# Mixture-of-experts block: a 32-row item size, plans two items ahead, and a new order of one item's matmuls

### What is the reference?

```python
# x: (1, 512, 1024) float32; 32 experts, top 4 of them for each token
h = rms_norm(x); proj = h @ w_in
...                                    # chunked attention, spatial gating, gated merge
x = x + merged @ w_out
h2 = rms_norm(x)
top_v, top_i = top_k(h2 @ router_w + router_b, 4); probs = softmax(top_v)
for each token and each of its 4 experts e:
    gate, up = split(h2 @ w_gate_up[e] + b_gate_up[e])     # 1024 -> 2 x 1024
    gate = minimum(gate, 7); up = clip(up, -7, 7)
    hh = (up + 1) * (gate * sigmoid(1.702 * gate))
    x += prob * (hh @ w_down[e] + b_down[e])               # 1024 -> 1024
```

### What does the change do?

Items with at most 32 tokens get a size of their own: 32 rows, four matmuls of 256 columns for each part of a chunk in place of two of 512, and one round of transposes and activation in place of two (its semaphores step by two, so that their counts stay the same). The plan is made two items ahead in place of one: it writes to its own PSUM columns and no longer waits for the results before it, and `plan_w` and `plan_i` hold one more stage. TensorE's order for item i becomes: the rest of chunks up to 5 with the plan of i+2 among them, the wait for the results of i-1, `turn_in` of i+1, chunks 6 and 7, round 0 of `turn`, chunk 0 of i+1, round 1 of `turn`, chunk 1 of i+1 (and 2, where i+1 has 32 or 64 rows), and the down chunks of i. The item left over is planned and turned in ahead in the same way. Each slot is now released through one of two counters, `up_used` and `down_used`.

```diff
-    SIZES = {64: [(64, 0)], 96: [(64, 0), (32, 512)], 128: [(128, 0)]}
-
-    ROUNDS = {64: [(0, 0, 256), (0, 256, 256)], 96: [(0, 0, 512), (1, 0, 256)], 128: [(0, 0, 512), (0, 512, 512)]}
+    SIZES = {32: [(32, 0)], 64: [(64, 0)], 96: [(64, 0), (32, 512)], 128: [(128, 0)]}
+
+    ROUNDS = {32: [(0, 0, 256)], 64: [(0, 0, 256), (0, 256, 256)], 96: [(0, 0, 512), (1, 0, 256)], 128: [(0, 0, 512), (0, 512, 512)]}
     EXTRA = S * TOPK // P - 1
+    LISTED = EXTRA + 2
...
             with eng.If(count < 65):
-                body(64)
+                with eng.If(count < 33):
+                    body(32)
+                with eng.Else():
+                    body(64)
+                eng.nop()
             with eng.Else():
                 with eng.If(count < 97):
                     body(96)
@@ -316,9 +324,16 @@
                     body(128)
                 eng.nop()
 
+        def per_round(size):
+
+            return 2 // len(ROUNDS[size])
+
+        def through_round(item, size, n_):
+            return item * 2 + per_round(size) * (n_ + 1)
+
         def turned_at(size, n_):
 
-            return (512 * n_, 512 * n_ + 256) if size == 64 else (0, 512)
+            return (512 * n_, 512 * n_ + 256) if size <= 64 else (0, 512)
...
+            gather(load(pool, N_AT + 2, S), 2)
             scatter(load(pool, N_AT, S), 0, first=True)
-            with pool.Fori(1, E - 1) as i:
-                n, nn = load(pool, i + N_AT, S), load(pool, i + (N_AT + 1), S)
-                gather(nn, i + 1)
+            with pool.Fori(1, E - 2) as i:
+                n, ahead = load(pool, i + N_AT, S), load(pool, i + (N_AT + 2), S)
+                gather(ahead, i + 2)
                 scatter(n, i)
 
             pool.wait_ge(routed, 1)
-            gather(rows_left(pool, 0), E)
-            scatter(load(pool, N_AT + E - 1, S), E - 1)
+            for b in range(2):
+                gather(rows_left(pool, b), E + b)
+                scatter(load(pool, N_AT + E - 2 + b, S), E - 2 + b)
             n_extra = load(pool, NX_AT, EXTRA)
             with pool.Fori(0, EXTRA) as b:
                 with pool.If(b < n_extra):
-                    n, nn = rows_left(pool, b), rows_left(pool, b + 1)
-                    gather(nn, b + (E + 1))
+                    n, ahead = rows_left(pool, b), rows_left(pool, b + 2)
+                    gather(ahead, b + (E + 2))
                     scatter(n, b + E)
...
             def shift_plan(base, at):
 
+                nc.vector.tensor_copy(plan_w[:, 4:6], plan_w[:, 2:4]).then_inc(dve_chain, 1)
+                nc.vector.tensor_copy(plan_i[:, 4:6], plan_i[:, 2:4]).then_inc(dve_chain, 1)
+                dve.wait_ge(dve_chain, base + at + 2)
                 nc.vector.tensor_copy(plan_w[:, 2:4], plan_w[:, 0:2]).then_inc(dve_chain, 1)
                 nc.vector.tensor_copy(plan_i[:, 2:4], plan_i[:, 0:2]).then_inc(dve_chain, 1)
-                dve.wait_ge(dve_chain, base + at + 2)
+                dve.wait_ge(dve_chain, base + (at + 4))
 
             def take_plan(item, first=False):
 
                 if not first:
                     dve.wait_ge(scattered, item * 32)
-                nc.vector.tensor_copy(plan_w[:, 4:6], plan_w[:, 2:4])
-                nc.vector.tensor_copy(plan_i[:, 4:6], plan_i[:, 2:4]).then_inc(plan_taken, 1)
+                nc.vector.tensor_copy(plan_w[:, 6:8], plan_w[:, 4:6])
+                nc.vector.tensor_copy(plan_i[:, 6:8], plan_i[:, 4:6]).then_inc(plan_taken, 1)
...
+            def start_item(i, base):
                 dve.wait_ge(plan_taken, i)
-                dve.wait_ge(plan_ready, i + 1)
+                dve.wait_ge(plan_ready, i + 2)
                 shift_plan(base, 0)
-                dve.wait_ge(gathered, i * 32 + 32)
+                dve.wait_ge(gathered, i * 32 + 2 * 32)
                 settle(dve)
-                by_rows(dve, nn, lambda size: plan(i + 1, size, i + 1, base, 2))
+
+            with dve.Fori(1, E - 2) as i:
+                base = i * STEP + B1
+                n, nn, ahead = (load(dve, i + (N_AT + k), S) for k in range(3))
+                start_item(i, base)
+                by_rows(dve, ahead, lambda size: plan(i + 2, size, i + 2, base, 4))
                 by_rows(dve, n, lift(i))
                 by_rows(dve, nn, turned_in(i + 1))
-                by_rows(dve, n, finish(i, i, base, 3))
+                by_rows(dve, n, finish(i, i, base, 5))
                 take_plan(i)
...
+            MORE = STEP + 1
+            base = (E - 2) * STEP + B1
+            for i in (E - 2, E - 1):
+                n = load(dve, N_AT + i, S)
+                start_item(i, base)
+                plan_extra(i + 2 - E, i + 2, base, 4)
+                by_rows(dve, n, lift(i))
+                by_rows(dve, load(dve, N_AT + i + 1, S) if i < E - 1 else rows_left(dve, 0), turned_in(i + 1))
+                by_rows(dve, n, finish(i, i, base, 6))
+                take_plan(i)
+                base = base + MORE
+            B2 = base
...
-                        last = mm(YD[:, VALS * n_:VALS * (n_ + 1)], onehot[:, n_, t, :], val_e[:, t, :], start=(t == 0),
+                        last = mm(found_at[:, VALS * n_:VALS * (n_ + 1)], onehot[:, n_, t, :], val_e[:, t, :], start=(t == 0),
...
+            EARLY = {32: 3, 64: 3, 96: 2, 128: 2}
+            MIDDLE = {32: 4, 64: 4, 96: 4, 128: 3}
+
+            def up_early(item):
+                return lambda size: up(item, list(range(1, EARLY[size])))(size)
+
+            def up_middle(item):
+                return lambda size: up(item, list(range(EARLY[size], MIDDLE[size])))(size)
+
+            def up_late(item):
+                return lambda size: up(item, list(range(MIDDLE[size], 6)))(size)
 
...
-            def turn(item):
+            def turn(item, rounds=(0, 1)):
 
                 def go(size):
-                    for n_, (blk, c0, w) in enumerate(ROUNDS[size]):
-                        o = SIZES[size][blk][1] + c0
-                        pe.wait_ge(gs_ready, item * 2 + (n_ + 1))
-                        pe.wait_ge(us_ready, item * 2 + (n_ + 1))
-                        if n_ and size != 64:
+                    pe.wait_ge(plan_ready, item + 3)
+                    for n_ in rounds[:len(ROUNDS[size])] if rounds[0] < len(ROUNDS[size]) else ():
+                        blk, c0, w = ROUNDS[size][n_]
+                        pe.wait_ge(gs_ready, through_round(item, size, n_))
+                        pe.wait_ge(us_ready, through_round(item, size, n_))
+                        if n_ and size > 64:
                             pe.wait_ge(turned_read, item * 2 + n_)
                         for at, src in zip(turned_at(size, n_), (gs, us)):
                             for c in range(0, w, P):
-                                pair = o + c // (2 * P) * 2 * P
+                                col = c0 + c
+                                pair = SIZES[size][blk][1] + col // (2 * P) * 2 * P
                                 last = nc.tensor.transpose(TT[:, at + c:at + c + P],
-                                                           every_other(src[:, pair:pair + 2 * P], c // P % 2), ident[:])
-                        last.then_inc(turned, 1)
+                                                           every_other(src[:, pair:pair + 2 * P], col // P % 2), ident[:])
+                        last.then_inc(turned, per_round(size))
                 return go
 
             def down(item):
 
                 def go(size):
+                    pe.wait_ge(xT_ready, item + 2)
...
             def item(i, n, nn):
 
-                by_rows(pe, n, up(i, [1]))
+                by_rows(pe, n, up_middle(i))
+                plan(i + 2)
+                by_rows(pe, n, up_late(i))
                 pe.wait_ge(y_ready, i)
-                plan(i + 1)
-                by_rows(pe, n, up(i, [2, 3, 4, 5, 6, 7]))
                 by_rows(pe, nn, turn_in(i + 1))
-                by_rows(pe, n, turn(i))
+                by_rows(pe, n, up(i, [6, 7]))
+                by_rows(pe, n, turn(i, [0]))
+
+                pe.wait_ge(gs_ready, i * 2 + 2)
+                pe.wait_ge(us_ready, i * 2 + 2)
                 by_rows(pe, nn, up(i + 1, [0]))
+                by_rows(pe, n, turn(i, [1]))
+                by_rows(pe, nn, up_early(i + 1))
                 by_rows(pe, n, down(i))
...
-            by_rows(pe, n, up(E - 1, [1]))
+            by_rows(pe, n, up_middle(E - 1))
+            plan(E + 1)
+            by_rows(pe, n, up_late(E - 1))
             pe.wait_ge(y_ready, E - 1)
-            plan(E)
-            by_rows(pe, n, lambda size: [step(size) for step in (
-                up(E - 1, [2, 3, 4, 5, 6, 7]), turn(E - 1), down(E - 1))])
+            by_rows(pe, rows_left(pe, 0), turn_in(E))
+            by_rows(pe, n, lambda size: [step(size) for step in (up(E - 1, [6, 7]), turn(E - 1), down(E - 1))])
             n_extra = load(pe, NX_AT, EXTRA)
             with pe.Fori(0, EXTRA) as b:
                 with pe.If(b < n_extra):
```

(88 more changed lines are left out.)

49 lines of the change are left out of this document (26 added, 23 removed).

### Where does the old version spend its time?

One profiled execution on the slowest core, in us unless ns is written; L12 is line 12 of the kernel. 1 busy time (PEld: TensorE's weight loads), 2 busy tenths in 40 slices (PEclk: granted clock), 3 DMA queues, 4 the chain that ended last, 5 costly groups with the idle time before them and its releaser, 6 DMA issues.

```text
span 1607.4 us, 24267 instructions
## 1 busy us (share of the span) xinstructions
PE 1404.7 (87%) x7992; PEld 703.1 (44%) x7993; DVE 484.4 (30%) x1346; ACT 237.7 (15%) x399; POOL 133.6 (8%) x142
## 2 busy tenths in 40 slices
PE   6999999997889899898999889979878886999965
PEld 5997666686233233333433323323322232443421
DVE  6734443343323222122222322232131122112221
ACT  3422564222010000000000000000000000000000
POOL 2000001000110111000011000100100100001010
PEclk9999999998899999999999999999998998999987
DMA  9330022264579998979788999999999999988770
GB/s 295 106 106 27 14 92 83 79 263 186 201 292 411 410 413 338 395 276 393 275 324 331 409 415 416 404 415 416 410 410 415 416 409 416 415 334 320 260 280 16
DMA packets 95754, 477.49 MB, mean 297 GB/s; under 512 B 8680, under 2 KB 33160, under 8 KB 45016
## 3 DMA queue, kind: packets, MB, share of 16 engines
q1 hardware_dynamic: 83168, 446.72, 69.4%
q0 software_dynamic: 11664, 29.51, 6.9%
q10 hardware_dynamic: 872, 0.57, 0.1%
HBM read 461.68 MB, written 15.09 MB: 297 GB/s over the span
## 4 chain that ended last, share of the span: by engine, by line
PE 55%; DMA 36%; DVE 4%; issue 3%; ACT 0%; DVEq 0%; SPq 0%; POOLq 0%; POOL 0%; ACTq 0%
DMA ring<-in_w_gate_up_dram 24%; PE PJ L1492 19%; PE SBK L1492 11%; DMA ring<-in_w_down_dram 9%; PE PJ L1280 9%; PE PJ L1323 7%; PE PJ L1332 3%; DMA work<-h_rows,plan_i 3%; PE TT L1530 2%; PE TT L1386 1%; PE SBK L1363 1%; PE TT L1373 1%; PE SBK L1476 1%; DVE work L1147 1%; DVE work L1149 0%
## 5 line engine op out<-in xcount | busy, mean ns | idle before, releaser
L1492 PE MATMUL PJ<-ring,work 128*64 128x512 f32 (+2 forms) x3264 | 640.0, 547 | 65.7 <-DMA ring<-in_w_gate_up_dram 56.2
L1492 PEld LDWEIGHTS PJ<-ring,work 128*64 128x64 f32 (+2 forms) x3264 | 213.7, 136 | 439.5 <-issue 361.9
L1492 PE MATMUL SBK<-ring,work 128*64 128x512 f32 (+2 forms) x1632 | 305.0, 531 | 4.7 <-DVE work L1156 4.6
L1492 PEld LDWEIGHTS SBK<-ring,work 128*64 128x64 f32 (+2 forms) x1632 | 108.6, 135 | 204.9 <-issue 184.7
L1118 DVE COPY work<-PJ 128x256 f32<-128x256 f32 (+1 forms) x66 | 29.4, 488 | 416.3 <-PE PJ L1492 416.3
L509 POOL DMA_INDIRECT out_dram<-work,plan_i x42 | 66.6, 1585 | 1007.7 <-issue 653.8
L724 ACT ACTIVATE work<-PJ 128x256 f32<-128x256 f32 (+1 forms) x66 | 25.4, 436 | 539.4 <-PE PJ L1492 539.4
L1045 DVE TENSOR_REDUCE plan_w<-SBK 128x2 f32<-128x6 f32 x34 | 5.6, 164 | 308.5 <-PE SBK L1465 308.5
L742 ACT ACTIVATE work<-SBK,plan_w 128x512 f32<-128x512 f32 (+2 forms) x42 | 27.7, 680 | 384.6 <-PE SBK L1492 384.6
L1530 PE MATMUL TT<-ident,work 128*128 128x128 f32 x332 | 57.3, 321 | 30.8 <-DVE work L1149 26.4
L1280 PE MATMUL PJ<-w_hi,hT_hi 128*128 128x256 f32 x256 | 73.5, 287 | 0.0
(11 more groups left out here) (226 smaller groups left out, 1245.3 us busy)
## 6 DMA issues: line engine op xcount, KB each, us to landing
ring<-in_w_gate_up_dram SPq DMA_DIRECT2D x264, 1024.0 KB, 7.3
ring<-in_w_down_dram SPq DMA_DIRECT2D x132, 1024.0 KB, 7.3
raw<-in_w_in_dram SPq DMA_DIRECT2D x18, 1024.0 KB, 10.0
raw<-in_w_out_dram SPq DMA_DIRECT2D x4, 1024.0 KB, 7.0
work<-in_x_dram SPq DMA_DIRECT2D x4, 512.0 KB, 5.2
raw<-in_w_branch_b_dram SPq DMA_DIRECT2D x2, 1024.0 KB, 5.2
work<-rel_rows POOLq DMA_DIRECT2D x8, 256.0 KB, 3.7
raw<-in_w_branch_a_dram SPq DMA_DIRECT2D x2, 1024.0 KB, 5.6
```

The costliest lines, as they stand in the source:

```text
L1492: ins = mm(dst[j * b:(j + 1) * b, off + col:off + col + n], lhs[:, off + c * P + j_in * b:off + c * P + (j_in + 1) * b], w[:, j * W + col: ...
```

### How long did it take before?

| what | value |
|---|---|
| median of 3 runs | 1608.14 us (1602.11 to 1608.66) |
| profiled execution, own time / span | 1609.12 us / 1607.4 us |
| PE, VectorE, ScalarE busy | 87%, 30%, 15% |
| granted TensorE clock, mean | 0.94 |
| read from HBM / written | 461.68 MB / 15.09 MB |
| weight chunks loaded into the ring | 264 up and 132 down, 1 MB each |
| results of items (L742), by form | 29 of 128x512, 9 of 128x256, 4 of 128x1024 |

### What did the forecast say?

After about 465 us the tighter of load and TensorE sets the pace. Savings of about 18 + 10 + 17 + 5 = 50 us, less 5 us for chunks awaited early, give 1563 us, range 1532 to 1592 us.

### Did it help?

Change in run time: +5.9%.

The changed kernel takes 1699.69 us (median of 4, 1698.06 to 1703.71) against 1606.11 us before (median of 4): a ratio of 1.0589, 95% interval 1.0557 to 1.0621. It is 94 us slower, and the forecast of 1563 us missed in sign.

A forecast was written before the change was run, and what follows sets the result against it.

The forecast's parts named there:

- waits removed: TensorE's gather (37.3 us) and VectorE (24.5 us) waits mostly go; about 18 us counted, from the TensorE-bound stretch, 640 to 925 us.
- smaller matmuls: Items of at most 32 tokens: perhaps five small, one or two where TensorE is the limit, 10 us.
- the last items: Tail from 1365 us: two 4 us pauses shrink and the 10 us before the last item nearly go, 17 us.
- Its one way to be slower: TensorE waits in order for early chunks, 2.5 us at each of a dozen places, plus longer VectorE plans: 1620 us; slower 0.06.
- half a chance that the last is small: Last item: if small, its halved matmuls save some 10 us more; half counted, 5 us.
- the stretch in which TensorE sets the pace: From 760 to 860 us, DMA share 0.84 and TensorE 92% busy, so TensorE savings show there.
- the waits for gathers: TensorE's waits for gathers of token rows from 465 us on, 37.3 us, mostly removed by planning two items ahead.
- the load-bound stretch: From 1060 to 1160 us the DMA share is 1.02, so nothing that TensorE saves shows there.
- the pause: Between 1552.53 and 1563.34 us the last item is planned and turned; these 10 us nearly go.

### Why was the prediction wrong?

**The main cause: VectorE needs 9.47 us for each of 14 empty passes of its last loop.** The changed kernel took 1699.69 us and was 94 us slower, where 45 us less had been forecast. With these inputs one item is left over, and the loop over such items has 15 passes on each engine. The change lengthened VectorE's code in this loop from about 201 to about 268 instructions and moved it. In the kernel before an empty pass takes 0.76 us. In the changed kernel it takes 9.47 us on average, in three waits; in one such pass they were 3.37 us after the jump back, 2.34 us between the loop's first and second instruction, and 3.78 us after the jump over the body. In the last 122 us an instruction queue moves 63 packets of code, and no weights or tokens are loaded. VectorE is done with its last item at 1564.4 us of the span, and 1564.4 + 14 x 9.47 = 1697.0 us, which is the span's end (1697.1 us). With one pass on VectorE in place of 15 the kernel took 1584.18 us; with 15 passes and the same loop moved by 20 no-operations, and the branches around them, that are jumped over, 1589.01 us. The same cuts on TensorE left the tail (1699.78 us with one pass, 1694.14 us with shorter code).

**The step that failed: the cost of passes that do nothing was put at nothing.** The forecast's sum had terms for waits removed, for smaller matmuls and for the last items, but none for VectorE's walk through the loop over items left over; the runs put it at 14 x 9.47 us, and 115.5 us less with one pass. Its one way to be slower, TensorE waiting in order for early weight chunks (1620 us), was another mechanism. The profile after shows that a kernel can be held up by an engine with no busy time: in the last 122 us every engine's busy time is 0.00 us. The trace of the kernel before could not price a slow pass, since there it takes 0.76 us, but it could have shown 14 empty passes of a loop whose code the change makes a third longer.

**Place and length together, neither alone.** A slow pass waits between two neighbouring instructions, which points at the end of a block of code between them. With VectorE's loop cut to some 204 instructions and begun at the same place, the kernel took 1586.05 us, its empty passes took 0.79 us, and the second instruction followed the first by 0.16 us in place of 2.34 us; the kernel before has 0.07 us there. Moving the uncut loop by the 20 no-operations removes all three waits. The kernel before with about 288 instructions in VectorE's loop has passes of 0.75 us (1600.87 us in all), and of 0.76 us with that loop moved by 120 no-operations (1600.74 us). The Trainium skill, in "Runtime: NRT & Kernel Launch", section "Instruction fetch mechanics", states that engines refill their instruction memory in blocks of 16 KiB (256 instructions), and that a taken branch to a target outside the current two-page window forces a fetch. The waits of the slow pass agree with this: two follow a taken branch. The packets on the instruction queue q14 in the last 122 us are of 8 KB, about five a pass. The rule does not explain the loop of 288 instructions behind the 120 no-operations: if a block ends at the slow loop's wait between neighbours, this loop reaches over two block ends, and still its passes take 0.76 us. A reading that fits all runs is that a pass is slow when it visits three blocks, first instruction, second instruction and end of the loop each in another; it was not tried by itself and stays a supposition.

**The size of 32 rows gave back what it gained.** The prediction gave it about 15 us: five small items, an estimate from the mean, one or two of them where TensorE is the limit, and half a chance that the last is small. There are three: the changed kernel has 12 result records of 256 columns, and the nine items of 96 rows account for nine. They are the 9th, the 14th and the last. The first two do lie in the stretch in which TensorE sets the pace: from the eighth to the 15th item's results the change took 233.4 us, and 239.4 us without the size of 32 rows, so it gains 6 us there. From the 31st to the 32nd item's results it took 44.1 us with that size and 38.3 us without, so those 6 us are lost again; with one pass on VectorE these two stretches took 233.4 and 44.4 us. In the changed kernel TensorE pauses four times around the last two items, each time waiting for nothing that the profile shows (start, us):

```profile
1506.88 2.81 issue
...
1537.94 2.80 issue
...
1546.13 2.89 issue
...
1549.37 2.83 issue
```

In each of these pauses one packet of 16 KB starts on another instruction queue (q8), so they look like code loading on TensorE too. Without the size of 32 rows one pause of this kind is left:

```profile
1536.83 2.69 issue
```

The last item did halve its up matmuls (15.73 us before, 5.39 + 3.18 = 8.57 us after), but its down matmuls took 6.61 us against 8.80, as TensorE was granted 0.55 of its full clock there and 0.81 before; the last two of the four pauses lie inside this item. Without the size of 32 rows the change took 1585.62 us, with it, and VectorE's loop at one pass, 1584.18 us: ratios of 0.9877 (0.9848 to 0.9907) and 0.9875 (0.9854 to 0.9896) to the kernel before, no difference. That the pauses are what cancels the gain was not tried by itself.

**The rest of the forecast gain came to less than half.** Apart from the tail, 45 us were forecast and 20 measured (1603.67 to 1584.18 us). The traces, read by the times at which ScalarE starts on the results of an item, tell where. The first item's results come 8 us later (473 for 465 us, and 472 without the size of 32 rows; why was not tested) and the eighth's at the same time. From the eighth to the 15th item, the stretch in which TensorE set the pace, 16 us are gained; 28 were forecast. There the waits for gathers vanished as forecast, and the DMA share rose from 0.91 to 0.97 (from 354 to 384 GB/s, 712 to 955 us), close to what the load-bound stretch shows (1.02). So the wait for gathers became a wait for weights: from 650 to 940 us TensorE waited 15.2 us for gathers and never for weights before, and 23.7 us for weights after. From the 15th to the 28th item the load sets the pace in both kernels, and nothing is gained, as forecast (414 us before, 417 after). The 28th to 32nd items take 175 us before and 174 after, where 8 us were forecast:

```profile
1370.00:1540.00 170.00, 157.91 (x808) 68.08 (x806) 38.17 (x103) 12.07 (x20) 13.89 (x11) 0.98 0.88 337
```

```profile
1370.00:1540.00 170.00, 154.08 (x841) 65.65 (x839) 45.76 (x138) 12.85 (x22) 12.27 (x10) 0.96 0.82 313
```

These are the windows of the kernel before (first) and after (second): TensorE isn't busier. Of TensorE's waits from 1360 to 1540 us, 8.1 us for the activation (longest 2.1) and 4.3 us for weights went, and these came:

```profile
PE PJ L1521 <- issue: 4.1, 2, 2.8
PE TT L1574 <- DVE work L1139: 3.6, 4, 0.9
PE TT L1574 <- DVE work L1170: 3.0, 1, 3.0
PE SBK L1505 <- issue: 1.4, 1, 1.4
```

The transposes of the next item used to stand between the last up chunk and the first round, and covered VectorE's copy out of PSUM. In the new order they stand ahead of chunks 6 and 7, so the first round waits for the copy, 32 times and 24.3 us in all; before it was 10 times and 3.9 us. The pause between the last two items shrank from 10.8 us (1552.53 to 1563.34) to 2.8 us (1537.94 to 1540.74), and the two pauses inside the last item, 2.89 and 2.83 us, took 5.7 us of that back. From the 32nd item's results to the last, 6.7 us are gained (39.3 us before, 32.6 after), where the forecast had about 9 us for the pause and 5 for the small last item.

**What was right.** The gathers' wait went to nothing from 465 us on, the load-bound stretch gained nothing, two small items lay where TensorE sets the pace and the last item was small, as the forecast had it, and the feared wait for early chunks did not make the kernel slower: without the tail it is 1.2% faster.

### What carries over to other kernels?

A change that adds code to a loop with run-time branches can have a cost on every engine that walks through the loop, also in passes that do nothing; count the passes, and read the branch records of all engines and the instruction queues where the page shows an empty stretch. Bound such a loop by its real number of passes, or leave it when there is no more to do; here one pass on VectorE in place of 15 took 115 us off. And price each part of a change by how often it applies, by the stage it applies in and by the code it adds: here a new size for three of 33 items gained 6 us in one stage, lost 6 us near the end, and with it came the tail of 115 us.

### What did the runs show of the hardware?

An empty pass of a VectorE loop of about 268 instructions took 9.47 us at one place in the code and 0.76 us behind 20 more no-operations; loops of about 201, 204, 226 and 288 instructions took 0.75 to 0.79 us. TensorE's loops of about 300 to 410 matmuls took 0.72 to 0.84 us for an empty pass. In code of TensorE that is run once, four pauses of 2.8 to 2.9 us each held the start of one 16 KB packet on an instruction queue. On the idle core the granted clock was 0.50, the 1.2 GHz level, and the last item's matmuls, after pauses of TensorE, ran at 0.55 to 0.59.
